# Loading the last seven weight chunks in 32-partition pieces, four in flight, in a hybrid decoder layer

## The chip, the cores and the metric

The kernel runs on 8 NeuronCores of one Trainium2 chip. Each core computes 32 of the 256 positions of the output; there is no traffic between cores, but every core reads all the weights from HBM. The metric is the device time of the slowest core in microseconds, as the median of several runs.

## What is computed

One decoder layer in float32 on x of 256 x 1024: a combined input projection, 8 heads of causal attention with ALiBi beside a gated linear recurrence with its convolution, an output projection, LayerNorm, a squared-ReLU MLP of width 4096, and a second LayerNorm.

```python
proj = einsum('bsd,de->bse', x, w_in)                 # 1024 x 2560
q, k, v, xr, gr = split(proj)
attn = moba_attention(q, k, v)
lru = rg_lru(causal_depthwise_conv(xr)) * gelu(gr)
mix = einsum('bse,ed->bsd', concat([attn, lru]), w_out)   # 1024 x 1024
x = layer_norm(ALPHA * x + mix)
h = square(relu(einsum('bsd,df->bsf', x, w_up) + b_up))   # 1024 x 4096
h = einsum('bsf,fd->bsd', h, w_down) + b_down             # 4096 x 1024
x = layer_norm(ALPHA * x + h)
```

## The kernel before

The weights are cut on the host into 46 chunks of 128 partitions x 2048 float32, 1024 KB each: 10 of w_in, 4 of w_out, 16 of w_up (14 to 29) and 16 of w_down (30 to 45). They go through `ring`, a tile of 17 slots; chunk n lives in slot n % 17.

SP (SyncE) issues every DMA in one queue. It first issues xt (the input), chunk 0, `rows` (biases, gains and a mask, 40 KB, into 4 partitions), and `par` (per-channel parameters, 18 KB), and then chunk after chunk. Before chunk n it waits until TensorE has used chunk n - 17 (`used(n - RING)`). Each chunk has the semaphore of its slot (`slot_in`), which a DMA raises by 16 when it has landed. Only chunk 45 is cut: its first half (512 KB) and then three column ranges of the second (256, 128, 128 KB), each with a semaphore of its own (`last_in`), so that TensorE can start on a part. The last DMA of the queue stores `y`.

TensorE runs the stages in program order. The function that matters here is `down(f)`, for f from 0 to 31: it multiplies h (4096 wide, in `h_t`) by the f-th half of the w_down chunks and accumulates into one PSUM bank, four groups of 32 rows at a time, so 4 matmuls of 32x256 (8 records in the profile) for each f. Two values of f share a chunk: f = 18, 19 use chunk 39, and f = 30, 31 use chunk 45. At each even f it waits for the chunk (`arrived(n)`). After f = 24 to 28, `keep_busy` puts in four identity transposes (L419, "warm block") whose result is not used. Behind the last matmul come `moments` and the second layer norm on VectorE, ScalarE and TensorE, and the store.

Names in the profile: `ring` are the weights, `bank` a PSUM bank, `decay` holds `h_t`, `kt` holds z in the layer norm. L410 is the matmul of `down`, L387 that of `up`, L191 the issue of a chunk, L189 that of a part of chunk 45.

Of the kernel before, what the change touches and what calls it, by code (L numbers as in the profile page):

```python
# [23 lines left out]
P = 128  # L24
# [16 lines left out]
CHUNK = 2048  # L41
RING = 17
BLK = 64
WARM_FROM, WARM_TO, WARM = 24, FF // P - 3, 4
ALPHA = 2.0 ** 0.25
SCALE = DH ** -0.5
# [5 lines left out]
N_CHUNKS = 46  # L52
# [10 lines left out]
def hybrid_layer(nc, xt_d, w_in_d, w_out_d, w_up_d, w_dn_d, gate_d, par_d, rows_d, out_d):  # L63
    with ExitStack() as ctx:
# [3 lines left out]
        def sem(name):  # L68
            return ctx.enter_context(nc.semaphore(name))
# [45 lines left out]


        slot_in = [sem(f"slot_in{n}") for n in range(RING)]
        last_in = [sem(f"last_in{n}") for n in range(1 + len(LAST))]
        xt_in = sem("xt_in")
        par_in, rows_in, gate_in, out_done = sem("par_in"), sem("rows_in"), sem("gate_in"), sem("out_done")  # L120
# [23 lines left out]
        def slot(n):  # L144
            return ring[:, n % RING, :]

        def arrived(n):

            return slot_in[n % RING], 16 * (n // RING + 1)

        def used(n):

            if n < K0:
                return xr_ok, 2 * (n - XR0 + 1)
            if n < Q0:
                return k_ok, 2 * (n - K0 + 1)
            if n < V0:
                return q_ok, 1
            if n < GR0:
                return v_ok, 2  # L160
            if n < OUT0:
                return gr_ok, 1
            if n < UP0:
                return mix_used, n - OUT0 + 1
            if n < DN0:
                return up_used, n - UP0 + 1
            return down_used, n - DN0 + 1
# [4 lines left out]
        @block.sync  # L172
        def _(sy):

            sy.dma_start(xt[:, :, :], xt_d).then_inc(xt_in, 16)
            sy.dma_start(slot(0), w_in_d[0]).then_inc(slot_in[0], 16)
            sy.dma_start(rows, rows_d).then_inc(rows_in, 16)
            sy.dma_start(par[:, :], par_d).then_inc(par_in, 16)
            for n in range(1, N_CHUNKS):
                src = (w_in_d[n] if n < OUT0 else w_out_d[n - OUT0] if n < UP0 else w_up_d[n - UP0] if n < DN0  # L180
                       else w_dn_d[n - DN0])
                if n == RING - 2:
                    sy.wait_ge(spread_ok, N_ROWS // 512)
                if n >= RING:
                    sy.wait_ge(*used(n - RING))
                if n == N_CHUNKS - 1:

                    for h, c in enumerate([slice(0, D)] + [slice(D + G * a, D + G * b) for a, b in LAST]):
                        sy.dma_start(slot(n)[:, c], src[:, c]).then_inc(last_in[h], 16)  # L189
                else:  # L190
                    sy.dma_start(slot(n), src).then_inc(slot_in[n % RING], 16)  # L191
                if n == 1:
                    sy.dma_start(gate_c, gate_d).then_inc(gate_in, 16)
            sy.wait_ge(ln_ok, 2)
            sy.dma_start(out_d, y[:, :]).then_inc(out_done, 16)
            sy.wait_ge(out_done, 16)
# [3 lines left out]
        def _(pool):  # L200
# [23 lines left out]
            for h in range(2):  # L224
                r = slice(h * BLK, (h + 1) * BLK)
                if h == 1:
# [11 lines left out]
        def _(pe):  # L238
# [13 lines left out]
            for j in range(JT):  # L252
                pe.wait_ge(*arrived(XR0 + j // 2))
                if j == 2:
                    pe.wait_ge(spread_w_ok, 3)
                    pe.wait_ge(rows_in, 16)
                    spread_rows(0)
                if j >= 2:
                    pe.wait_ge(xr_out, j - 1)
                channels(XR0 + j // 2, j, bank[j % 2][:, 0:SEQ], xr_ok)  # L260

            def keys(j):
                pe.wait_ge(*arrived(K0 + j // 2))
                if j >= 2:
                    pe.wait_ge(k_out, j - 1)
                channels(K0 + j // 2, j, bank[2 + j % 2][:, 0:SEQ], k_ok)
# [11 lines left out]
            for j in range(JT):  # L278
                pe.wait_ge(conv_ok, j + 1)
                for n in range(2):  # L280
                    i = pe.matmul(bank[(0, 1, 6, 7)[j]][:, n * SEQ:(n + 1) * SEQ], gate_w[:, n, j, :],  # L281
                                  xc[:, j * SEQ:(j + 1) * SEQ], start=True, stop=True)
# [4 lines left out]
            def own_rows(chunk, dst, done):  # L287

                for k in range(KT):
                    if k % 4 == 0:  # L290
                        pe.wait_ge(*arrived(chunk + k // 4))
                    w = slot(chunk + k // 4).rearrange("p (k c) -> p k c", k=4)
                    for g in range(G):
                        i = pe.matmul(dst[g * OWN:(g + 1) * OWN, 0:P], xt[:, k, FIRST_OWN:],  # L294
                                      w[:, k % 4, g * P:(g + 1) * P], start=k == 0, stop=k == KT - 1)
                i.then_inc(done, 1)
# [5 lines left out]
            for k in range(KT):  # L302
                g, b = divmod(k, 2)
                i = pe.matmul(bank[5][g * OWN:(g + 1) * OWN, b * P:(b + 1) * P], xt[:, k, FIRST_OWN:], ident[:, :],
                              start=True, stop=True)
# [19 lines left out]
            for n in range(2):  # L325
                for g in range(G):
                    h = G * n + g
                    i = pe.matmul(bank[2 + n][g * OWN:(g + 1) * OWN, 0:SEQ], qt[:, h, :], kt[:, h // 2, :],  # L328
                                  start=True, stop=True)
# [4 lines left out]
            for n in range(2):  # L334
                pe.wait_ge(prob_ok, n + 1)
                for s in range(2):
                    i = pe.transpose(bank[n][:, s * P:(s + 1) * P], prob[:, n, s * P:(s + 1) * P], ident[:, :])
# [5 lines left out]
            for h in range(HEADS):  # L343
                if h % G == 0:
                    pe.wait_ge(pt_out, h // G + 1)
                r, c = (h % 2) * DH, (h // 2) * OWN
                for s in range(2):
                    i = pe.matmul(bank[2][r:r + DH, c:c + OWN], vs[:, s, h * DH:(h + 1) * DH],  # L348
                                  prob_t[:, h // G, s, (h % G) * OWN:(h % G + 1) * OWN], start=s == 0, stop=s == 1)
# [4 lines left out]
            for n, k in enumerate(OUT_TILES):  # L354
# [5 lines left out]
                for g in range(G):  # L360
                    i = pe.matmul(bank[3][g * OWN:(g + 1) * OWN, 0:QW], cat[:, k, :],  # L361
                                  w[:, n % 2, g * QW:(g + 1) * QW], start=n == 0, stop=n == KT - 1)
# [15 lines left out]
            for b in range(2):  # L378
                i = pe.transpose(bank[0][:, b * P:(b + 1) * P], x1[:, b * P:(b + 1) * P], ident[:, :])
# [17 lines left out]
            def down(f):  # L397

                n, last = DN0 + f // 2, f == FF // P - 1
                if n == N_CHUNKS - 1:  # L400
                    pe.wait_ge(last_in[f % 2], 16)
                elif f % 2 == 0:
                    pe.wait_ge(*arrived(n))
                w = slot(n)[:, (f % 2) * D:(f % 2 + 1) * D]
                u, g0, b = f // 16, f // 4 % 4, f % 4
                for m, (a, c) in enumerate(LAST if last else [(0, QW)]):
                    if m > 0:
                        pe.wait_ge(last_in[1 + m], 16)
                    for g in range(G):
                        i = pe.matmul(bank[1][g * OWN:(g + 1) * OWN, a:c], h_t[:, u, b, g0 * OWN:(g0 + 1) * OWN],  # L410
                                      w[:, G * a + g * (c - a):G * a + (g + 1) * (c - a)], start=f == 0,
                                      stop=last and c == QW)
                if f % 2 == 1:
                    i.then_inc(down_used, 1)
# [14 lines left out]
            for f in range(FF // P):  # L429
                if f == 4:  # L430
                    turn_h(1)
                if f == 16:
                    pe.wait_ge(ht_out, 2)
                down(f)
                if WARM_FROM <= f < WARM_TO:
                    keep_busy(WARM)
# [239 lines left out]
def _layouts(inp):  # L676
# [11 lines left out]
        "gates": np.ascontiguousarray(np.stack([np.asarray(inp["w_rg"])[0], np.asarray(inp["w_ig"])[0]])  # L688
                                      .reshape(2, JT, P, BLK).transpose(2, 0, 1, 3)),
        "par": np.ascontiguousarray(np.concatenate(  # L690
# [41 lines left out]
```

## Time and profile before

| | us |
|---|---|
| median of 3 runs | 162.62 (162.16 to 162.89) |
| the profiled execution | 162.31 |
| its span, slowest core (6) | 160.6 |
| spans of all cores | 157.9 to 160.6 |
| TensorE busy | 122.3 (76% of the span) |
| DMA queue q1 | 49.74 MB, 91.8% of 16 engines' span |

The profile is of the slowest core. The span goes from its first to its last instruction; what the profiled execution took beyond it is start and end around the program. A matmul's end is modelled, so a busy TensorE is not one at its peak. "DMA share" is how busy the core's 16 DMA engines were, and can pass 1 in a short stretch; GB/s is what they moved.

### The profile page before, as it was taken

The numbers are of one execution on the slowest core, as the hardware profiler recorded it, in microseconds if no ns is written. First come the engines' busy times: TensorE is split into PE (matmuls) and PEld (weight loads), VectorE is DVE, ScalarE is ACT, GpSimd is POOL, SyncE is SP. The second block draws the span as 40 slices with busy tenths as digits, with TensorE's granted clock in tenths as the row PEclk, the third lists the DMA queues.
The fourth block names the chain that finished last, engine by engine and source line by source line (L and its number), as shares of the span: only waits on it lengthen the run. The fifth ranks groups of instructions, "written<-read, shape, count | busy, mean of one in ns | idle before, by whom it ended". The sixth has DMA issues, their size and how long they took to land.

```text
span 160.6 us, 2066 instructions; the slowest of 8 cores (157.9 to 160.6 us)
## 1 busy us (share of the span) xinstructions
PE 122.3 (76%) x890; PEld 65.1 (41%) x890; DVE 31.7 (20%) x87; ACT 30.2 (19%) x58; POOL 5.6 (3%) x21
## 2 busy tenths in 40 slices
PE   0029999999999899999669995456745856759971
PEld 0017868568888643456312220012211212214441
DVE  0007029940020466403320300021000000000013
ACT  3000020320499734344110010000100000000010
POOL 7000600000000000000000000000000000000000
PEclk9999999977999999999978987557555555555685
DMA  4999999999999999999999999999999999999500
GB/s 122 239 315 312 345 339 318 353 351 341 347 355 347 331 341 347 331 353 347 326 361 337 312 314 306 345 363 331 324 361 339 351 359 341 337 355 293 195 6 33
DMA packets 7649, 49.87 MB, mean 311 GB/s; under 512 B 980, under 2 KB 1364, under 8 KB 1748
## 3 DMA queue, kind: packets, MB, share of 16 engines
q1 hardware_dynamic: 7640, 49.74, 91.8%
q8 instruction: 7, 0.11, 0.4%
q14 instruction: 2, 0.02, 0.1%
HBM read 49.60 MB, written 0.13 MB: 310 GB/s over the span
## 4 chain that ended last, share of the span: by engine, by line
PE 49%; DMA 43%; SPq 3%; DVE 1%; ACT 1%; issue 1%; DVEq 0%
PE bank L248 21%; DMA ring<-w_dn_dram 20%; DMA ring<-w_up_dram 17%; PE bank L314 9%; DMA ring<-w_in_dram 6%; PE bank L410 4%; PE bank L241 3%; SPq L191 3%; PE bank L419 3%; PE bank L294 2%; PE bank L361 2%; PE bank L281 2%; PE bank L387 1%; PE bank L348 1%; PE bank L328 1%
## 5 line engine op out<-in xcount | busy, mean ns | idle before, releaser
L248 PE MATMUL bank<-xt,ring 128*128 128x256 f32 x128 | 33.3, 425 | 11.2 <-DMA ring<-w_in_dram 11.2
L410 PE MATMUL bank<-ring,decay 128*32 128x256 f32 (+2 forms) x272 | 28.9, 565 | 14.1 <-DMA ring<-w_dn_dram 14.1
L248 PEld LDWEIGHTS bank<-xt,ring 128*128 128x128 f32 x128 | 27.4, 216 | 17.2 <-issue 11.2
L387 PE MATMUL bank<-ring,root 128*32 128x512 f32 x128 | 19.4, 751 | 5.6 <-DMA ring<-w_up_dram 5.1
L410 PEld LDWEIGHTS bank<-ring,decay 128*32 128x32 f32 x272 | 9.3, 147 | 32.6 <-DMA ring<-w_dn_dram 21.7
L314 PE MATMUL bank<-ring,xt 128*128 128x512 f32 x32 | 14.2, 596 | 0.0
L387 PEld LDWEIGHTS bank<-ring,root 128*32 128x32 f32 x128 | 3.9, 124 | 18.7 <-DMA ring<-w_up_dram 9.8
L503 ACT ACTIVATE root<-kt,neg_local 128x256 f32<-128x256 f32 x2 | 1.0, 507 | 46.7 <-DVE neg_local L625 46.7
L661 DVE SCALAR_TENSOR_TENSOR kt<-root,bank 128x256 f32<-128x256 f32 x1 | 0.4, 422 | 46.5 <-PE bank L410 46.5
L314 PEld LDWEIGHTS bank<-ring,xt 128*128 128x128 f32 x32 | 5.9, 191 | 7.1 <-issue 7.1
L515 ACT COPY decay<-bank 128x512 f32<-128x512 f32 x2 | 1.2, 586 | 30.7 <-PE bank L394 30.7
L655 DVE TENSOR_TENSOR gate_r<-bank,spread 128x512 f32<-128x512 f32 x2 | 1.4, 692 | 24.3 <-PE bank L387 24.3
L563 DVE SCALAR_TENSOR_TENSOR xc<-xrp,par,xc 128x256 f32<-128x256 f32 x12 | 5.8, 485 | 0.4
L241 PE MATMUL bank<-ring,spread_w 4*128 4x512 f32 x10 | 4.8, 608 | 0.0
L419 PE MATMUL bank<-ident 128*128 128x128 f32 x20 | 4.7, 375 | 0.0
L419 PEld LDWEIGHTS bank<-ident 128*128 128x128 f32 x20 | 3.0, 188 | 3.4 <-issue 3.4
L454 ACT COPY xrp<-bank 128x256 f32<-128x256 f32 x4 | 1.5, 372 | 14.3 <-PE bank L248 14.3
L294 PE MATMUL bank<-ring,xt 128*32 128x128 f32 x128 | 3.9, 274 | 0.0
L579 DVE TENSOR_TENSOR gate_i<-gate_i,xc 128x1024 f32<-128x1024 f32 x1 | 1.2, 1224 | 13.4 <-ACT gate_i L469 13.4
L294 PEld LDWEIGHTS bank<-ring,xt 128*32 128x32 f32 x128 | 3.4, 110 | 1.1 <-issue 1.1
L361 PE MATMUL bank<-ring,cat 128*32 128x256 f32 x64 | 3.7, 380 | 0.0
L281 PE MATMUL bank<-xc,gate_w 128*128 128x256 f32 x16 | 3.6, 379 | 0.0
(113 smaller groups left out, 79.0 us busy)
## 6 DMA issues: line engine op xcount, KB each, us to landing
ring<-w_up_dram SPq DMA_DIRECT2D x16, 1024.0 KB, 26.0
ring<-w_dn_dram SPq DMA_DIRECT2D x15, 1024.0 KB, 32.8
ring<-w_in_dram SPq DMA_DIRECT2D x10, 1024.0 KB, 21.6
ring<-w_out_dram SPq DMA_DIRECT2D x4, 1024.0 KB, 34.2
xt<-xt_dram SPq DMA_DIRECT2D x1, 1024.0 KB, 6.6
ring<-w_dn_dram SPq DMA_DIRECT2D x1, 512.0 KB, 32.3
prob<-gates_dram SPq DMA_DIRECT2D x1, 256.0 KB, 12.6
ring<-w_dn_dram SPq DMA_DIRECT2D x1, 256.0 KB, 30.9
```

Of the source, the lines that this page charges most:

```text
L191: sy.dma_start(slot(n), src).then_inc(slot_in[n % RING], 16)
L241: pe.matmul(bank[2 + n][:, :], spread_w[:, :], rows[:, 512 * n:512 * (n + 1)], start=True, stop=True).then_inc(spread_ok, 1)
L248: i = pe.matmul(dst, w[:, j % 2, k, :], xt[:, k, :], start=k == 0, stop=k == KT - 1)
L281: i = pe.matmul(bank[(0, 1, 6, 7)[j]][:, n * SEQ:(n + 1) * SEQ], gate_w[:, n, j, :], xc[:, j * SEQ:(j + 1) * SEQ], start=True, stop=True)
L294: i = pe.matmul(dst[g * OWN:(g + 1) * OWN, 0:P], xt[:, k, FIRST_OWN:], w[:, k % 4, g * P:(g + 1) * P], start=k == 0, stop=k == KT - 1)
L314: i = pe.matmul(bank[4 + s][:, :], xt[:, k, s * P:(s + 1) * P], w[:, k % 4, :], start=k == 0, stop=k == KT - 1)
L328: i = pe.matmul(bank[2 + n][g * OWN:(g + 1) * OWN, 0:SEQ], qt[:, h, :], kt[:, h // 2, :], start=True, stop=True)
L361: i = pe.matmul(bank[3][g * OWN:(g + 1) * OWN, 0:QW], cat[:, k, :], w[:, n % 2, g * QW:(g + 1) * QW], start=n == 0, stop=n == KT - 1)
L387: i = pe.matmul(bank[4 + u][g * OWN:(g + 1) * OWN, :], x1_t[:, k % 2, (k // 2) * OWN:(k // 2 + 1) * OWN], w[:, g, :], start=k == 0, stop=k ...
L410: i = pe.matmul(bank[1][g * OWN:(g + 1) * OWN, a:c], h_t[:, u, b, g0 * OWN:(g0 + 1) * OWN], w[:, G * a + g * (c - a):G * a + (g + 1) * (c ...
L419: pe.transpose(bank[7][:, 0:P], ident[:, :], ident[:, :])
L563: V.scalar_tensor_tensor(dst, xrp[:, j, t:t + SEQ], par[:, c:c + 1], bias_t[:, j, :] if t == 0 else dst, ALU.mult, ALU.add).then_inc(conv_ ...
```

## The change

The chunks 39 to 44 are no longer one DMA each but four, of 32 partitions x 2048 each (256 KB), numbered i = 0 to 23 over the six chunks. Eight new semaphores (`tail_in`) take turns. Before SP issues piece i it waits until piece i - 4 has landed. Chunk 45 keeps its four parts, but the first is issued only when piece 21 has landed and the second when piece 23 (the last) has. TensorE waits for the four pieces of a chunk before its first matmul on it.

```diff
+TAIL, PIECES, AHEAD, TAIL_SEMS = 39, 4, 4, 8
...
+        def piece_arrived(i):
+
+            return tail_in[i % TAIL_SEMS], 16 * (i // TAIL_SEMS + 1)
...
                 if n == N_CHUNKS - 1:
+                    last_piece = (N_CHUNKS - 1 - TAIL) * PIECES
 
                     for h, c in enumerate([slice(0, D)] + [slice(D + G * a, D + G * b) for a, b in LAST]):
+                        if h == 0:
+                            sy.wait_ge(*piece_arrived(last_piece - AHEAD + 1))
+                        if h == 1:
+                            sy.wait_ge(*piece_arrived(last_piece - 1))
                         sy.dma_start(slot(n)[:, c], src[:, c]).then_inc(last_in[h], 16)
+                elif n >= TAIL:
+
+                    for q in range(PIECES):
+                        i = (n - TAIL) * PIECES + q
+                        r = slice(q * P // PIECES, (q + 1) * P // PIECES)
+                        if i >= AHEAD:
+                            sy.wait_ge(*piece_arrived(i - AHEAD))
+                        sy.dma_start(slot(n)[r], src[r]).then_inc(tail_in[i % TAIL_SEMS], 16)
                 else:
                     sy.dma_start(slot(n), src).then_inc(slot_in[n % RING], 16)
...
                 if n == N_CHUNKS - 1:
                     pe.wait_ge(last_in[f % 2], 16)
+                elif n >= TAIL and f % 2 == 0:
+                    for q in range(PIECES):
+                        pe.wait_ge(*piece_arrived((n - TAIL) * PIECES + q))
                 elif f % 2 == 0:
                     pe.wait_ge(*arrived(n))
```

On SP, the end of the queue before, with what each issue waits for (`up_used`: TensorE is done with an older w_up chunk; the group of 14 ends with chunk 44):

```order
L191 DMA ring<-w_dn_dram 128x2048 [waits up_used] x14
L189 DMA ring<-w_dn_dram 128x1024 [waits up_used]
L189 DMA ring<-w_dn_dram 128x512
L189 DMA ring<-w_dn_dram 128x256 x2
L195 DMA out_dram<-y 128x256 [waits ln_ok]
```

The same place after, from chunk 38 to the second piece of chunk 41, and then from the last piece of chunk 44:

```order
L210 DMA ring<-w_dn_dram 128x2048 [waits up_used] x8
L208 DMA ring<-w_dn_dram 32x2048 [waits up_used]
L208 DMA ring<-w_dn_dram 32x2048 x3
L208 DMA ring<-w_dn_dram 32x2048 [waits tail_in0,up_used]
L208 DMA ring<-w_dn_dram 32x2048 [waits tail_in1]
L208 DMA ring<-w_dn_dram 32x2048 [waits tail_in2]
L208 DMA ring<-w_dn_dram 32x2048 [waits tail_in3]
L208 DMA ring<-w_dn_dram 32x2048 [waits tail_in4,up_used]
L208 DMA ring<-w_dn_dram 32x2048 [waits tail_in5]
```

```order
L208 DMA ring<-w_dn_dram 32x2048 [waits tail_in3]
L200 DMA ring<-w_dn_dram 128x1024 [waits tail_in5,up_used]
L200 DMA ring<-w_dn_dram 128x512 [waits tail_in7]
L200 DMA ring<-w_dn_dram 128x256 x2
```

Six issues have become 24, all but the first four behind a landing.

On TensorE, the matmuls of chunks 41 and 42 before:

```order
L410 MATMUL bank1<-ring,decay 32x256 [waits slot_in7]
L410 MATMUL bank1<-ring,decay 32x256 x7
L410 MATMUL bank1<-ring,decay 32x256 [waits slot_in8]
L410 MATMUL bank1<-ring,decay 32x256 x3
L419 MATMUL bank7<-ident 128x128 x4
```

and after:

```order
L432 MATMUL bank1<-ring,decay 32x256 [waits tail_in2,tail_in3,tail_in1,tail_in0]
L432 MATMUL bank1<-ring,decay 32x256 x7
L432 MATMUL bank1<-ring,decay 32x256 [waits tail_in6,tail_in7,tail_in5,tail_in4]
L432 MATMUL bank1<-ring,decay 32x256 x3
L441 MATMUL bank7<-ident 128x128 x4
```

The matmuls and their order are the same; one wait has become four.

## Rows read from the trace of the kernel before

**Rows 1.** The cores: span and mean granted TensorE clock.

```profile
core 4: 157.9 us, clock 0.807
core 5: 159.3 us, clock 0.808
core 6: 160.6 us, clock 0.799
```

**Rows 2.** The page, 40 slices of 4.0 us each: DMA busy tenths and GB/s.

```profile
DMA  4999999999999999999999999999999999999500
GB/s 122 239 315 312 345 339 318 353 351 341 347 355 347 331 341 347 331 353 347 326 361 337 312 314 306 345 363 331 324 361 339 351 359 341 337 355 293 195 6 33
```

**Rows 3.** Windows of core 6, last stage; last three columns PEclk, DMA share, GB/s.

```profile
core 6: us, PE busy (x) PEld busy (x) DVE busy (x) ACT busy (x) POOL busy (x), PEclk, DMA share, GB/s
105.00:120.00 15.00, 9.73 (x76) 3.08 (x76) 1.38 (x2) 0.58 (x1) 0.00 (x0) 0.57 1.00 345
...
145.00:149.00 4.00, 4.00 (x28) 1.74 (x24) 0.00 (x0) 0.00 (x0) 0.00 (x0) 0.50 0.95 284
...
150.00:151.00 1.00, 1.00 (x8) 0.73 (x12) 0.00 (x0) 0.00 (x0) 0.00 (x0) 0.69 0.59 214
151.00:152.00 1.00, 1.00 (x12) 0.48 (x4) 0.00 (x0) 0.00 (x0) 0.00 (x0) 0.81 0.15 59
152.00:153.00 1.00, 1.00 (x12) 0.39 (x11) 0.00 (x0) 0.00 (x0) 0.00 (x0) 0.81 0.18 56
153.00:154.00 1.00, 1.00 (x12) 0.56 (x14) 0.00 (x0) 0.00 (x0) 0.00 (x0) 0.81 0.03 9
```

**Rows 4.** The chain that ended last, core 6: start us, us, what.

```profile
1.24 9.81 DMA ring<-w_in_dram
...
78.16 27.27 DMA ring<-w_up_dram
...
111.97 32.76 DMA ring<-w_dn_dram
144.74 0.04 issue
144.78 1.08 PE bank L410 x8
...
157.99 0.48 DVE y L640
```

**Rows 5.** TensorE in order of time, core 6: start us, us, what, [idle before <-releaser].

```profile
133.00 1.94 PE L410 MATMUL bank<-ring,decay 128*32 128x256 f32 x16 [0.85 <-DMA ring<-w_dn_dram]
...
135.96 1.93 PE L410 MATMUL bank<-ring,decay 128*32 128x256 f32 x16 [1.02 <-DMA ring<-w_dn_dram]
...
138.78 1.94 PE L410 MATMUL bank<-ring,decay 128*32 128x256 f32 x16 [0.89 <-DMA ring<-w_dn_dram]
...
142.25 1.94 PE L410 MATMUL bank<-ring,decay 128*32 128x256 f32 x16 [1.54 <-DMA ring<-w_dn_dram]
...
144.78 1.08 PE L410 MATMUL bank<-ring,decay 128*32 128x256 f32 x8 [0.60 <-DMA ring<-w_dn_dram]
...
148.90 1.08 PE L410 MATMUL bank<-ring,decay 128*32 128x256 f32 x8
...
153.46 1.79 PE L410 MATMUL bank<-ring,decay 128*32 128x256 f32 x40
```

**Rows 6.** SP's issues in order of time, core 6.

```profile
1.71 0.37 SPq L177 DMA_DIRECT2D ring<-rows_dram  x1
```

**Rows 7.** DMA issues, core 6: KB each, us from issue to landing.

```profile
out_dram<-y SPq DMA_DIRECT2D x1, 128.0 KB, 1.7
```

**Rows 8.** Windows of the start, core 6, columns as in rows 3.

```profile
8.00:8.50 0.50, 0.00 (x0) 0.00 (x0) 0.00 (x0) 0.00 (x0) 0.00 (x0) 1.00 1.18 426
...
10.00:10.50 0.50, 0.00 (x0) 0.00 (x0) 0.00 (x0) 0.00 (x0) 0.00 (x0) 1.00 0.70 183
```

**Rows 9.** Windows of the start, core 0, columns as in rows 3.

```profile
10.50:11.00 0.50, 0.00 (x0) 0.00 (x0) 0.00 (x0) 0.00 (x0) 0.00 (x0) 1.00 1.08 194
11.00:11.50 0.50, 0.00 (x0) 0.00 (x0) 0.00 (x0) 0.00 (x0) 0.00 (x0) 1.00 0.67 197
11.50:12.00 0.50, 0.00 (x0) 0.00 (x0) 0.00 (x0) 0.00 (x0) 0.00 (x0) 1.00 1.17 442
```

More of the change, by code:

```diff
@@ L117, in hybrid_layer @@
         slot_in = [sem(f"slot_in{n}") for n in range(RING)]
+        tail_in = [sem(f"tail_in{n}") for n in range(TAIL_SEMS)]
         last_in = [sem(f"last_in{n}") for n in range(1 + len(LAST))]
```

## The prediction

> **What bounds the kernel now.** I read four views, in this order. First the cores: the slowest is core 6 with 160.6 us, the others lie between 157.9 and 159.5, and all cores run the same program [rows 1]. The profiled execution took 162.31 us, so 1.71 us lie around the span; it is 0.3 us under the median of 162.62, well inside the spread of the three runs, and I sum against it. Then the 40 slices and the windows: from 8 us to about 149 us the DMA engines are busy without a gap, and the queue moves some 306 to 363 GB/s [rows 2]; in the down projection it is 345 GB/s over 15 us [rows 3]. One chunk is 1024 KB, 1.049 MB, so a chunk takes 1.049 / 345 = 3.04 us. Third, the chain that ended last: from 78 us on it is DMA into the ring, then TensorE from 144.78 us to the end of the down matmuls, then the last layer norm [rows 4]. Fourth, TensorE's order of time: chunks 38 to 42 start at 133.00, 135.96, 138.78, 142.25 and 144.78, each after a wait for its DMA [rows 5]. From 144.78 on TensorE waits for nothing: it works through the eight half-chunks of chunks 42 to 45, the first five each with a warm block of identity transposes, and its last 40 matmul records end at 153.46 + 1.79 = 155.25. So before the change the last chunks are loaded *just* ahead of their use: chunk 42's landing sets the end, the 10.5 us of matmuls behind it hide chunks 43 to 45, and 160.60 - 155.25 = 5.35 us of norm and store follow.
>
> The same windows show a straggler. From 150 to 154 us the queue moves 214, 59, 56 and 9 GB/s [rows 3]: most engines have finished, and two or three of the 16 still work for some 3 us. That is the thing a limit on what is in flight could cure, because a chunk counts as arrived only when the slowest engine has delivered.
>
> **The change, part by part.**
>
> *TensorE.* Its matmuls and their order stay; before six matmuls one wait becomes four. All but the last of the four are met by the time the last is, so the cost is what "issue" shows between a landing and the matmul, 0.04 us [rows 4]; six of those, all hidden while chunks are late. I cost it at nothing; if not hidden it is 0.2 us.
>
> *SP.* Six issues of 1024 KB become 24 of 256 KB, and the issue in one wait order is now: piece i waits for piece i - 4, the large part of chunk 45 for piece 21, the rest of it for piece 23. An issue that nothing holds up takes 0.37 us (L177, [rows 6]); one is due every 0.76 us at 345 GB/s, so the queue itself keeps up. Behind each waiting issue stand only the later pieces and the store of y, which waits for the last norm anyway. Nobody but TensorE's down matmuls waits for the pieces.
>
> *The window.* When piece i lands, three pieces, 3 x 0.76 = 2.28 us of work, are still queued. The nearest row for the round trip is the store of y, 1.7 us for 128 KB [rows 7], of which 0.37 us is moving the bytes at 345 GB/s: 1.3 us without them. 1.3 is under 2.28, so the window by itself should not starve the engines, with 0.9 us to spare for jitter. At the start of the tail the gap is real for the early engines: piece 0 lands for the slowest engine about a quarter chunk after chunk 38, 133.00 + 0.76 = 133.8, and piece 4 starts to move at 133.8 + 1.3, about 135.0. By then the fast engines have emptied their four pieces and the straggler has nearly caught up; everything restarts level at 135.0, and chunk 39 costs nothing extra.
>
> *The rate of a 32-partition piece.* This is the term that decides, and no row of before shows such a transfer. The bounds: a whole 128-partition chunk gives 345 GB/s, and half microseconds of it 426 and more [rows 8, 9]. The other end is the only transfer with few partitions, the 40 KB `rows` DMA into four partitions, issued right behind chunk 0 and so due when that is in, at 11.05 on core 6 [rows 4]. At that place the whole queue drops to 183 GB/s on core 6, and to 194 and 197 on core 0, while the half microseconds around it reach 426 and 442 [rows 8, 9]: a 40 KB transfer costs the queue some 150 KB, (345 - 190) GB/s over 1 us, four times its own bytes. The `par` transfer, 18 KB in all and so made of small packets, goes beside it, so the drop is not its alone. Still it says that where the bytes go matters, not only how many. All 16 engines now write the same 32 partitions, four pieces in turn. I take half of core 6's best rate, 426 / 2 = 213 GB/s, since the low row is nearer in kind (few partitions) than the high one; the ends for the range are 183 and 345. At 213 GB/s a chunk takes 4.92 us.
>
> The Trainium skill has a rule that bears on this (SBUF — State Buffer, section on Door 1, the DMA port swizzle): partitions 0 to 31 reach only 8 of the 16 DMA ports of SBUF, as do 32 to 63, and it gives 189 GB/s for 32 partitions against 328 for 128 at 1 MiB. By that figure, as an estimate, a chunk would take 5.55 us and the sum below come to 173.1 us. The drop at the `rows` transfer agrees in direction; no row here shows the 32-partition case itself.
>
> *The sum.* Chunks 40 to 44: 135.0 + 5 x 4.92 = 159.6 us. Chunk 45, again over all partitions, 512 KB of it already queued: + 3.04 = 162.6. The last 64 columns of matmuls, + 0.3 (eight of the short ones at about 0.04): TensorE ends at 162.9 instead of 155.25. Its own work no longer shows: a chunk of two half-chunks with their warm blocks takes 148.90 - 144.78 = 4.1 us at a granted clock of 0.50, the 1.2 GHz level [rows 3, 5], under 4.92. So + 7.65 us; span 160.6 + 7.65 = 168.25, + 1.71 = 170.0 us. With 183 GB/s it is 5.73 a chunk, + 4.1: 174.1. Where engines drift apart by two pieces they write different partitions; if that lifts the rate to 280 GB/s (3.75 us) it is 170.0 - 5.9 = 164.1.
>
> **Rivals.**
>
> *A, pieces at full rate and the straggler cured* (ends on the other side). With 345 GB/s chunk 42 lands at 135.0 + 3 x 3.04 = 144.1 instead of 144.74, and the matmuls behind it still hide the rest (last landing 135.0 + 6 x 3.04 = 153.3, end 154.6): 161.7. If engines kept level save most of the straggler's 3 us on every chunk, chunk 42 and the last landing come up to 2.5 us sooner: 159.8. I price it at 160.8. It decides where the rate of a piece is above about 330 GB/s and the round trip under 2.28 us. For it: 59, 56 and 9 GB/s in the last windows. Against: the drop beside the four-partition transfer.
>
> *B, pieces at full rate but the window too short.* Each piece must now be delivered by the slowest of 16 engines before the fourth behind it is even issued. If jitter makes a round of four pieces 3.8 us instead of 3.04, chunk 44 lands at 135.0 + 19.0 = 154.0, the last bytes at 157.0, and the time is 157.3 + 5.35 + 1.71 = 164.4 us. For it: only 0.9 us of slack against a straggler of 3 us. Against: that straggler speeds up while the others are held.
>
> *C, the change does nothing in the tail*, because TensorE hides the last chunks: the 10.5 us are cover for chunks 43 to 45 only, so a slower 40 to 42 comes through at once. This holds the forecast only if the rate is near 345; it is the weak form of A, at 162.3 us.
>
> **How the numbers follow.** Forecast, half rate: 0.66, with a range of its own of 164.1 to 174.1. A: 0.13. B: 0.12. C: 0.09. A measurement of this kernel can tell some 0.5% (0.8 us) from no change. Faster by more than that is A, 0.13; within it C, 0.09; slower the forecast and B, 0.78. The range must hold 8 in 10: 162.5 to 174.0 takes in nearly all of the forecast, B, and some of C, and leaves A out. The predicted time is the forecast's, 170.0.
>
> **What would show each step.** In the windows from 135 to 160 us the rate should stand near 213 GB/s with the DMA share still near 1; 345 there means A or C, and about 280 with a share clearly below 1 means B. TensorE should start chunks 40 to 44 some 4.9 us apart, wait before each, and wait again for the last parts of chunk 45; the 256 KB issues should take about 5 us to land in the steady part, against under 3.5 for A. The end behind TensorE should stay 5.35 us. The prediction fails if engines fall into two groups that write different partitions, or if the drop at 10 to 11.5 us was the small packets' doing.

## The result, and the profile after

The changed kernel takes 175.7 us (175.64 to 175.79, 4 runs) against 162.7 us before (162.16 to 162.89, 4 runs): a ratio of 1.0815, interval 1.0783 to 1.0847, 13.0 us slower. The forecast was 170.0 us with a range up to 174.0. The side was right, the size was not. In some executions the cores of one die run slower than the others; the ratios here leave such executions out and the medians do not, which matters below for e3, e4, e5 and e10 (one of four each), e6 (two of four) and e1 (three of four, so that it has no ratio).

The page of the changed kernel has this row, which answers to the GB/s of [rows 2]; a slice is 4.35 us:

```profile
GB/s 143 256 310 297 348 343 326 358 348 331 356 335 343 337 348 341 352 343 326 339 320 307 348 330 358 307 356 343 324 320 162 170 224 218 213 222 185 209 40 30
```

Up to the thirtieth slice, 130 us, it is the old kernel. Then the rate falls to half, and from 139 us on it stays at about two thirds of what it was. The windows of the slowest core, core 1 (last three columns PEclk, DMA share, GB/s; they answer to [rows 3]), split the tail into four stretches:

```profile
127.00:130.00 3.00, 2.07 (x21) 0.59 (x16) 0.00 (x0) 0.00 (x0) 0.00 (x0) 0.50 1.04 341
130.00:133.00 3.00, 1.15 (x12) 0.19 (x4) 0.00 (x0) 0.00 (x0) 0.00 (x0) 0.50 0.98 161
133.00:136.00 3.00, 0.89 (x12) 0.51 (x16) 0.00 (x0) 0.00 (x0) 0.00 (x0) 0.50 0.50 128
...
136.00:152.00 16.00, 6.85 (x60) 2.20 (x52) 0.00 (x0) 0.00 (x0) 0.00 (x0) 0.50 0.99 217
...
160.00:164.00 4.00, 2.43 (x24) 1.13 (x23) 0.00 (x0) 0.00 (x0) 0.00 (x0) 0.81 0.78 139
164.00:168.00 4.00, 1.76 (x36) 0.62 (x32) 0.00 (x0) 0.00 (x0) 0.00 (x0) 0.80 0.45 152
```

Read the last two columns together. From 130 to 133 us the engines are busy and yet move only 161 GB/s. From 133 to 136 half of them have nothing to do. From 136 on they are all busy again (0.99) at 217 GB/s, for 16 us and more. At the end, 160 to 168, they are idle part of the time once more. A low rate at a full share says that each engine is slow; a low rate at a low share says that work is missing. Both are here, in different stretches. How low the rate falls from 130 to 133 us differs between the cores, from 161 on this one to 216; the rate from 136 to 152 us differs little, 212 to 224.

In the thin stretches about two of the 16 engines still deliver while the others have nothing: the share is 0.12 from 135.5 to 136.5 us, and again 0.12, at 33 GB/s, from 166.0 to 167.5 us, the last before the end. The straggler that the change might have cured is still there.

The chain that ended last (it answers to [rows 4]) counts the same in chunks, since each link is an issue of SP and the landing it leads to, one round of four pieces:

```profile
107.20 30.30 DMA ring<-w_dn_dram
...
137.52 5.83 DMA ring<-w_dn_dram
...
143.37 4.75 DMA ring<-w_dn_dram
...
148.14 4.77 DMA ring<-w_dn_dram
...
152.93 4.76 DMA ring<-w_dn_dram
...
157.71 4.31 DMA ring<-w_dn_dram
...
162.03 5.13 DMA ring<-w_dn_dram
...
167.21 1.15 PE bank L432 x24
```

And TensorE in order of time (it answers to [rows 5]; L432 is the matmul that was L410): chunks 38 to 42 start at 135.11, 137.64, 143.49, 148.26 and 153.04, and now it also waits for chunks 43 to 45, which its own work had hidden before.

```profile
135.11 1.93 PE L432 MATMUL bank<-ring,decay 128*32 128x256 f32 x16 [3.97 <-DMA ring<-w_dn_dram]
137.64 1.93 PE L432 MATMUL bank<-ring,decay 128*32 128x256 f32 x16 [0.59 <-DMA ring<-w_dn_dram]
143.49 1.93 PE L432 MATMUL bank<-ring,decay 128*32 128x256 f32 x16 [3.91 <-DMA ring<-w_dn_dram]
148.26 1.94 PE L432 MATMUL bank<-ring,decay 128*32 128x256 f32 x16 [2.84 <-DMA ring<-w_dn_dram]
153.04 1.08 PE L432 MATMUL bank<-ring,decay 128*32 128x256 f32 x8 [2.85 <-DMA ring<-w_dn_dram]
...
167.21 1.10 PE L432 MATMUL bank<-ring,decay 128*32 128x128 f32 x24 [1.28 <-DMA ring<-w_dn_dram]
```

### The profile page after: what moved, and what is told of

Its sections match the earlier page's. It is cut to its first block, busy times and chain, and to the rows that moved or that the text cites. A ratio compares the mean times of both kernels' runs of the same rounds, so it can differ in the third digit from the quotient of the medians.

```text
span 174.0 us, 2102 instructions; the slowest of 8 cores (171.4 to 174.0 us)
## 1 busy us (share of the span) xinstructions
PE 123.6 (71%) x890; PEld 65.6 (38%) x890; DVE 31.7 (18%) x87; ACT 30.2 (17%) x58; POOL 5.6 (3%) x21
## 4 chain that ended last, share of the span: by engine, by line
DMA 54%; PE 39%; SPq 3%; DVE 1%; ACT 1%; issue 1%; DVEq 0%
DMA ring<-w_dn_dram 34%; PE bank L267 19%; DMA ring<-w_up_dram 14%; PE bank L333 8%; DMA ring<-w_in_dram 6%; PE bank L260 3%; PE bank L313 2%; SPq L208 2%; PE bank L300 2%; PE bank L380 1%; SPq L210 1%; PE bank L406 1%; PE bank L432 1%; PE bank L367 1%; PE bank L347 1%
## 5 line engine op out<-in xcount | busy, mean ns | idle before, releaser
L432 PE MATMUL bank<-ring,decay 128*32 128x256 f32 (+2 forms) x272 | 30.2, 575 | 26.8 <-DMA ring<-w_dn_dram 26.8
L267 PE MATMUL bank<-xt,ring 128*128 128x256 f32 x128 | 33.0, 423 | 11.5 <-DMA ring<-w_in_dram 11.5
L432 PEld LDWEIGHTS bank<-ring,decay 128*32 128x32 f32 x272 | 9.4, 147 | 46.5 <-issue 29.7
L406 PE MATMUL bank<-ring,root 128*32 128x512 f32 x128 | 18.9, 737 | 4.8 <-DMA ring<-w_up_dram 4.4
```

The source lines that it names most:

```text
L267: i = pe.matmul(dst, w[:, j % 2, k, :], xt[:, k, :], start=k == 0, stop=k == KT - 1)
L406: i = pe.matmul(bank[4 + u][g * OWN:(g + 1) * OWN, :], x1_t[:, k % 2, (k // 2) * OWN:(k // 2 + 1) * OWN], w[:, g, :], start=k == 0, stop=k ...
```

## The experiments

The change does two things at once: it writes 32 partitions at a time, and it allows four pieces in flight. Theory P says the first is what is slow, theory W the second. All times are medians, each with its ratio to the kernel before on the same chip. The runs were made on different chips, so differences between two of them are taken by their ratios, times 162.7 us. GB/s and DMA share are of the window from 136 to 152 us of one core, in most rows the slowest; over the eight cores the rate spreads by up to 55 GB/s. In the rows with 163 to 165 us the loading runs out towards the end of this window, as it does in the kernel before, which has two windows for comparison.

| run | piece | in flight | us | ratio (interval) | GB/s | DMA share |
|---|---|---|---|---|---|---|
| before | 128 x 2048 | no limit | 162.7 | | 347 (125 to 141), 305 (136 to 152) | 1.00, 0.92 |
| changed | 32 partitions | 4 | 175.7 | 1.082 (1.078 to 1.085) | 217 | 0.99 |
| e2 | 32 partitions | no limit | 172.8 | 1.063 (1.056 to 1.070) | 234 | 1.03 |
| e4 | 64 partitions | no limit | 173.4 | 1.064 (1.055 to 1.072) | 229 | 1.02 |
| e9 | 32, halves in turn | no limit | 170.3 | 1.049 (1.041 to 1.058) | 259 | 1.02 |
| e6 | 32 partitions | 8 | 175.4 | 1.069 (1.058 to 1.080) | 228 | 1.02 |
| e7 | 32, every fourth | 4 | 170.5 | 1.051 (1.043 to 1.058) | 239 | 0.80 |
| e1 | 512 columns | 4 | 176.7 | none | 244 | 0.87 |
| e3 | 512 columns | no limit | 167.1 | 1.025 (1.016 to 1.034) | 296 | 0.98 |
| e10 | 512 columns, block | 4 | 171.9 | 1.056 (1.047 to 1.066) | 253 | 0.89 |
| e12 | 512 columns, block | 8 | 165.4 | 1.016 (1.012 to 1.020) | 292 | 0.94 |
| e11 | 512 columns, block | no limit | 163.4 | 1.005 (1.001 to 1.008) | 312 | 1.01 |
| e13 | whole chunk | 2 | 163.7 | 1.007 (1.004 to 1.010) | 278 | 0.89 |
| e5 | 32 partitions | 4, not for chunk 45 | 174.5 | 1.072 (1.065 to 1.079) | | |

By its ratio e6 is about 174 us, and e4 about 173. The four executions of e1 took 174.7 to 180.0 us.

### Column pieces with the window (e1)

```diff
-                        r = slice(q * P // PIECES, (q + 1) * P // PIECES)
+                        c = slice(q * CHUNK // PIECES, (q + 1) * CHUNK // PIECES)
...
-                        sy.dma_start(slot(n)[r], src[r]).then_inc(tail_in[i % TAIL_SEMS], 16)
+                        sy.dma_start(slot(n)[:, c], src[:, c]).then_inc(tail_in[i % TAIL_SEMS], 16)
```

> The same 24 pieces of 256 KB, the same window of four, the same waits of TensorE, but a piece is 512 columns of all 128 partitions in place of 32 partitions. Theory P (all 16 engines writing the same 32 partitions is what is slow): the queue keeps over 300 GB/s in the tail, TensorE starts chunks 41 to 43 some 3.0 to 3.3 us apart, time 162 to 165 us. Theory W (the window is what is slow, each round of four pieces is limited by its round trip): rounds of 4.7 us stay, time 174 to 176 us.

It took 176.7 us, about what W expected (174 to 176), and taken alone it would have killed P. But its share says 0.87 (0.80 to 0.88 over the cores), where the changed kernel has 0.99 (0.93 to 1.00): it is slow in another way. The same time from two different causes is why the next three runs were needed.

### The pieces without the window (e2)

```diff
-TAIL, PIECES, AHEAD, TAIL_SEMS = 39, 4, 4, 8
+TAIL, PIECES, AHEAD, TAIL_SEMS = 39, 4, 4, 24
...
-                        if h == 0:
-                            sy.wait_ge(*piece_arrived(last_piece - AHEAD + 1))
-                        if h == 1:
-                            sy.wait_ge(*piece_arrived(last_piece - 1))
...
-                        if i >= AHEAD:
-                            sy.wait_ge(*piece_arrived(i - AHEAD))
```

> The same 24 pieces of 32 partitions, but SP waits for no landing, neither before the pieces nor before chunk 45 (24 semaphores in place of 8). Theory P: 4.7 to 4.8 us a chunk stay; what goes is the stretch at the start of the tail in which fast engines stand idle (161 and 128 GB/s) and the late issue of chunk 45, together 4 to 6 us, so 169 to 172 us. Theory W: back to 162 to 164 us.

172.8 us, with no wait at all. The windows of its core 1, from 130 us on:

```profile
130.00:133.00 3.00, 1.14 (x12) 0.20 (x4) 0.00 (x0) 0.00 (x0) 0.00 (x0) 0.50 1.00 156
133.00:136.00 3.00, 1.04 (x12) 0.67 (x16) 0.00 (x0) 0.00 (x0) 0.00 (x0) 0.50 0.99 224
136.00:152.00 16.00, 6.69 (x59) 2.06 (x50) 0.00 (x0) 0.00 (x0) 0.00 (x0) 0.50 1.03 234
```

The 156 GB/s at 130 us and the low steady rate are still there, so they are the pieces' own. The idle stretch from 133 to 136 us, share 0.50, is gone (0.99), so that was the window's. The engines never lack work here and still deliver two thirds of 347 GB/s: writing 32 neighbouring partitions is slow by itself, and costs 10.3 us (0.0631 x 162.7).

P had expected 169 to 172 us, with 4 to 6 us won back from the two idle stretches; by the ratios it is 3.0 us. TensorE of core 1, chunks 38 to 42, shows where they are not:

```profile
134.96 1.94 PE L425 MATMUL bank<-ring,decay 128*32 128x256 f32 x16 [3.82 <-DMA ring<-w_dn_dram]
139.65 1.94 PE L425 MATMUL bank<-ring,decay 128*32 128x256 f32 x16 [2.76 <-DMA ring<-w_dn_dram]
144.21 1.93 PE L425 MATMUL bank<-ring,decay 128*32 128x256 f32 x16 [2.62 <-DMA ring<-w_dn_dram]
148.74 1.94 PE L425 MATMUL bank<-ring,decay 128*32 128x256 f32 x16 [2.60 <-DMA ring<-w_dn_dram]
153.20 1.08 PE L425 MATMUL bank<-ring,decay 128*32 128x256 f32 x8 [2.53 <-DMA ring<-w_dn_dram]
```

The changed kernel had 135.11, 137.64, 143.49, 148.26 and 153.04: the idle stretch that the window makes at 133 to 136 us delays none of these chunks. The chain of e2 has chunk 44 landing at 162.01 us, as in the changed kernel, and from there the two differ:

```profile
128.50 33.52 DMA ring<-w_dn_dram
162.01 0.14 issue
...
163.70 2.76 PE bank L425 x40
```

TensorE ends the down matmuls at 166.46 us, 1.9 us before the changed kernel's 168.36. The medians over the eight cores say the same: chunk 42 starts at 151.7 us in e2 and 151.6 in the changed kernel, and the down matmuls end at 163.7 and 166.7. So in the changed kernel the window costs 3.0 us, all of it behind the start of chunk 42.

### Column pieces without the window (e3)

The edits of e1 and e2 together.

> Control: column pieces of 256 KB without the window. Both theories: within 1 us of before (162.7). A time above 164 would mean that packets of 2 KB in place of 8 KB, or 24 semaphores and 18 more issues, cost something by themselves.

167.1 us, where both theories said under 164. The control failed, so e1 was not clean: a column piece reads 2 KB out of each source row of 8 KB, and something in this form of piece costs 4 us even with no wait. The chunk had to be read another way.

### Blocks: the same reads, written to all partitions (e10, e11, e12)

The host lays out chunks 39 to 44 so that a piece is a contiguous block of 256 KB in HBM, the block that the changed kernel's piece also reads, but it goes to 512 columns of all 128 partitions.

```diff
                         r = slice(q * P // PIECES, (q + 1) * P // PIECES)
+                        c = slice(q * CHUNK // PIECES, (q + 1) * CHUNK // PIECES)
...
-                        sy.dma_start(slot(n)[r], src[r]).then_inc(tail_in[i % TAIL_SEMS], 16)
+                        sy.dma_start(slot(n)[:, c], src[r].rearrange("r (a c) -> (r a) c", a=4)).then_inc(tail_in[i % TAIL_SEMS], 16)
...
+        chunk = shared["w_dn"][m].reshape(32, 4, PIECES, CHUNK // PIECES)
+        shared["w_dn"][m] = chunk.transpose(2, 0, 1, 3).reshape(P, CHUNK)
```

e10 keeps the window of four, e11 has none, e12 has eight pieces in flight (`AHEAD` 8).

> The window of four as in the changed kernel and the same 256 KB blocks read from HBM, each block contiguous, but written as 512 columns of all 128 partitions (the weights of chunks 39 to 44 are laid out for that on the host; packets of 2 KB). It takes the scattered reads out of the column pieces. If the window alone costs: the DMA share stays under 0.9 and rounds take 3.6 to 4.4 us, time 168 to 172 us. If the column pieces were slow by their scattered reads: share near 1, rounds of 3.0 to 3.3 us, time 162 to 165 us.

> The same blocks without any window. If the size of the packets and the number of transfers cost nothing: 162 to 163.5 us. If the column pieces without window (167.1 us) were slow because of 2 KB packets or 24 issues and not because of scattered reads: 166 to 168 us again.

> Eight blocks of 256 KB in flight, each written to all 128 partitions. With four it was 171.9 us at rounds of 4.2 us, without a window 163.4. If a round is set by what is in flight over the time that one needs (1.05 MB in 4.2 us), eight give more than the 345 GB/s that the memory gives and the loss nearly goes: 163.5 to 165.5 us. If each wait on the slowest of 16 engines costs by itself, however much is queued: 168 to 171 us.

All three came out as one branch said: 171.9, 163.4 and 165.4 us. e11 is the control that holds: 24 transfers with 2 KB packets cost under 1 us. It reads the same blocks as e2, also without waits, and differs from it in the partitions written (and in the size of the packets), so it is also the cleanest measure of P: 9.5 us by the ratios. The window alone, on pieces that are otherwise harmless, costs 8.4 us by the ratios (e10 against e11), and with twice as much in flight 1.8 (e12). Of e10's loss only 2.9 us are there when chunk 42 starts (medians of the cores, 148.1 against 145.2 us); the rest comes behind it, where chunk 45 is held back. The chain of e10 on its core 1, the slowest, shows rounds of four pieces:

```profile
136.56 3.88 DMA ring<-w_dn_dram
140.46 4.34 DMA ring<-w_dn_dram
144.82 4.24 DMA ring<-w_dn_dram
149.08 4.42 DMA ring<-w_dn_dram
153.51 2.91 DMA ring<-w_dn_dram
156.44 6.36 DMA ring<-w_dn_dram
```

A round is the time from the issue of a piece to its landing, because the issue of the fourth piece behind it hangs on that. The last row is the late part of chunk 45. The DMA issues of e10 give the median of a round:

```profile
ring<-w_dn_dram SPq DMA_DIRECT2D x25, 256.0 KB, 4.3
```

With 1.049 MB in flight and 4.3 us from issue to landing the queue moves about 1.049 / 4.3 = 244 GB/s, and its window says 253, share 0.89 (227 to 253 and 0.89 to 0.97 over the cores):

```profile
136.00:152.00 16.00, 8.61 (x68) 3.21 (x68) 0.00 (x0) 0.00 (x0) 0.00 (x0) 0.50 0.89 253
```

In e12, with 2.1 MB in flight, the same row is:

```profile
ring<-w_dn_dram SPq DMA_DIRECT2D x25, 256.0 KB, 7.4
```

7.4 us gives 283 GB/s by the same division (292 in its window). So the time to land is not a constant of the transfer: it grows with what is queued ahead of it.

### Sixty-four partitions (e4)

```diff
-TAIL, PIECES, AHEAD, TAIL_SEMS = 39, 4, 4, 8
+TAIL, PIECES, AHEAD, TAIL_SEMS = 39, 2, 4, 12
```

without any wait, as in e2.

> Pieces of 64 neighbouring partitions (512 KB, two to a chunk), no window. If 0 to 63 reach no more of the memory's write side than 0 to 31: 225 to 240 GB/s in the tail as with pieces of 32, time 171.5 to 174 us. If the rate grows with the number of partitions in a transfer: over 300 GB/s, 162 to 166 us.

173.4 us and 229 GB/s over 16 us on its slowest core:

```profile
136.00:152.00 16.00, 5.88 (x52) 2.15 (x56) 0.00 (x0) 0.00 (x0) 0.00 (x0) 0.50 1.02 229
```

Twice the partitions in a transfer, and no more rate than the 234 of 32 (228 to 239 GB/s over the cores, against 230 to 251 in e2). Between 32 and 64 it is not the number of partitions that counts, and not the size of the transfer either. This is what the Trainium skill says (SBUF — State Buffer, Door 1, the DMA port swizzle): 0 to 31 and 0 to 63 reach the same 8 of the 16 ports, and the trace agrees, 234 and 229 GB/s. The page's own figures, 189 and 196 GB/s, are lower than those here.

### The halves in turn, and every fourth partition (e9, e7)

e9 is e2 with the pieces of a chunk in another order:

```diff
                         i = (n - TAIL) * PIECES + q
+                        q = (0, 2, 1, 3)[q]
```

> Pieces of 32 partitions without a window, in the order 0, 2, 1, 3 in place of 0, 1, 2, 3, so that lower and upper half of the partitions alternate from piece to piece. If the two halves have separate paths and engines that are a piece apart no longer meet, the rate rises above 229 GB/s, to 250 or more, time 166 to 171 us. If all engines stay in step: 172 to 173.5 us as without it.

The rate went from 234 to 259 GB/s (share 1.02; 255 to 265 over the cores, against 230 to 251 in e2) and the time to 170.3 us: the bytes, sizes and sources are those of e2, only the order differs. So neighbouring pieces of the same half hinder each other, and pieces of different halves less. It is a part of the way only. That most engines stay in step and still meet in one half would explain the rest; no run shows it.

e7 keeps the window and takes partitions q, q + 4, q + 8 and so on as piece q:

```diff
-                        r = slice(q * P // PIECES, (q + 1) * P // PIECES)
+                        r = slice(q, P, PIECES)
```

> As the changed kernel, window included, but piece q holds the partitions q, q + 4, q + 8 and so on: again 32 partitions and 256 KB, spread over the whole height. If what is slow is that 32 neighbouring partitions share few paths into the memory (P in its port form): rounds of four pieces get shorter than 4.7 us, in the best case 3.1, time 164 to 171 us. If any set of 32 partitions is slow (few partitions at a time): 174 to 177 us.

170.5 us, in the range of the port form: 32 partitions again, yet 5 us faster than 32 neighbours. Its window shows that what is left is the other cause, since the share is down to 0.80 (0.80 to 0.93 over the cores):

```profile
136.00:152.00 16.00, 7.01 (x60) 2.68 (x52) 0.00 (x0) 0.00 (x0) 0.00 (x0) 0.57 0.80 239
```

It also ends near e10, which has the window and nothing else (171.9 us). The records of single packets in these traces say the same without any sum. From 137 to 152 us an 8 KB packet took, as the median, 599 ns in the changed kernel, 567 in e2, 591 in e4, 507 in e9, and 309 in e7, which is what it took in the kernel before (309, from 125 to 141 us). Neighbouring partitions nearly double the time of each packet; 32 partitions spread over the height do not. And the 2 KB packets took 84 ns both in e10 and in e11: the window does not slow a packet, it leaves engines without one.

### Eight pieces of 32 partitions (e6), and chunk 45 let go (e5)

e6 has `AHEAD` 8. e5 drops the two waits before chunk 45.

> The changed kernel with eight pieces of 32 partitions in flight in place of four. The steady rate is set by the 32 partitions (229 GB/s without any window), so it should rise only from 217 to about 229 GB/s; the idle stretch at the start of the tail shrinks, since early engines have twice the work queued. Expected 172.5 to 174.5 us, between the changed kernel (175.7) and no window (172.8). If the window is what holds the rate, it would fall to 166 to 169 us.

> The changed kernel without the two waits before chunk 45; the window on the 24 pieces stays. If the late issue of chunk 45 costs the 2 us by which the last stretch was longer than forecast: 173 to 174 us, and the last landing 3.0 to 3.5 us after the last piece. If those waits cost nothing because the queue is full anyway: 175.7 us.

e6, by its ratio about 174 us, has 228 GB/s at a share of 1.02, near the rate of e2: with 32 partitions the window holds the steady rate down only a little. e5 comes to 174.5 us, 1.6 us under the changed kernel by the ratios, but its interval ends where the other begins. The waits before chunk 45 cost something like that, shown no better than so; the comparison with e2 above puts the loss at the same place.

### Whole chunks, two in flight (e13)

```diff
-TAIL, PIECES, AHEAD, TAIL_SEMS = 39, 4, 4, 8
+TAIL, PIECES, AHEAD, TAIL_SEMS = 39, 1, 2, 4
...
                         if h == 0:
-                            sy.wait_ge(*piece_arrived(last_piece - AHEAD + 1))
-                        if h == 1:
-                            sy.wait_ge(*piece_arrived(last_piece - 1))
+                            sy.wait_ge(*piece_arrived(last_piece - AHEAD))
```

> No pieces: chunks 39 to 44 stay whole (1024 KB, 128 partitions), at most two in flight; chunk 45 waits for chunk 43. This is the aim of the change (keep the engines level) without its two costs. If levelling the engines is worth anything, the straggler's 3 us at the end shrink and it is 160.5 to 162 us; if what is gained by it is lost again by engines that wait, 162.5 to 165 us.

163.7 us, ratio 1.007 (1.004 to 1.010): no gain from a limit in flight, even without small pieces. In the window from 136 to 140 us the share of its core 3 is 0.69, where the kernel before has 1.00:

```profile
136.00:140.00 4.00, 2.92 (x28) 0.79 (x20) 0.00 (x0) 0.00 (x0) 0.00 (x0) 0.57 0.69 250
```

Whatever levelling may save, engines without work lose it again; whether the engines were in fact level was not measured. No version tried is faster than the kernel before.

## Why the prediction was right in its cause and short in its size

The measured time is 5.7 us above the forecast and 1.7 above its range. Two terms of the sum were too small, by 3.4 and 3.0 us; with one of them alone the time would have stayed inside the range.

**"Everything restarts level at 135.0, and chunk 39 costs nothing extra": wrong, and 3.4 us too early.** This is the first of the two steps that failed. The forecast had chunk 40 in at 135.0 + 4.92 = 139.9; it came at 143.35. The gap that the forecast looked at, the wait for piece 0, is not the reason, because e2 has no wait and gets chunk 40 no sooner (TensorE starts it at 144.21, here at 143.49). What was put at nothing is the slow writing itself. The pieces of chunk 39 are written by the early engines while others are still on chunk 38, and the whole queue falls to 161 GB/s at a share of 0.98 (156 in e2): TensorE got chunk 38 at 135.1 instead of about 132. e11, whose pieces go to all partitions, keeps 323 to 348 GB/s in the same 3 us. Then chunk 39 needs the time of any other 32-partition chunk, whether its engines wait in between or not.

**Chunk 45 in 3.04 us, matmuls behind it 0.3 us: too short by 3.0 us.** This is the second step that failed. From 162.01 to TensorE's end at 167.21 + 1.15 = 168.36 it took 6.35 us. The share is 0.78 and then 0.45 in the windows after 160 us: the first part waits for piece 21 and the rest for piece 23, so half of the chunk is issued only when the queue has nearly run dry, and the last bytes hang on about two engines. In e2, without these waits, the same stretch is 166.46 - 162.01 = 4.45 us, so the waits are 1.9 us of the 3.0. The other 1.1 would have been missing anyway: in e2 TensorE waits for nothing behind chunk 44 and needs the 4.45 us for its own matmuls on chunks 44 and 45, which the forecast had taken to be hidden.

**"The window by itself should not starve the engines": wrong as a rule, and paid for at the end.** It set a fixed 1.3 us against 2.28 us of queued work, as if all engines drained evenly. e10 measures the whole trip at 4.3 us where 3.04 would do, and the window's price alone at 8.4 us; e12 shows the trip growing to 7.4 us with twice the queue, so a fixed part of 1.3 us was the wrong model. That the slowest of 16 engines is what holds a landing is seen at the start and the end of the tail (share 0.12 while a landing is due); for the rounds between it is argued. Rival B had this mechanism and priced the whole at 164.4 us with a round of 3.8 us; e10, which is that case, took 171.9. Its round was under by 0.5 us, and it charged nothing for the late issue of chunk 45. And B stood beside the forecast as an either-or, although nothing keeps both causes from acting. In the changed kernel the 32 partitions hid most of it: a chunk takes about 4.3 us in e10 and 4.5 in e2, so until chunk 42 the writing is the tighter of the two, and the window added 3.0 us, not 8.4.

**The rate of a 32-partition piece: right in size and cause, by a guess that was partly lucky.** The forecast took 213 GB/s and 4.92 us a chunk. Measured: 217 GB/s, and from the end of chunk 40 at 143.35 us to the end of chunk 44 at 162.01 four chunks, 4.67 us each. That is 1.0 us less than forecast over the four. The 256 KB issues took 4.8 us to land as the median, where the forecast said about 5. e2, e4, e9, e7 and the packet times show that the cause is where the bytes are written. But 213 was half of a half-microsecond peak at a share of 1.18, and the pieces alone reach 230 to 251 GB/s (e2).

**The row of the small transfer [rows 8, 9]** pointed the right way, but it was no proof. Two of its three low rows have a share of 0.70 and 0.67, so there a third of the engines' time was missing work and not slow writing; and core 1, whose rows were not shown, has 264, 348 and 246 GB/s from 10.0 to 11.5 us, no such drop. The small packets beside it remain, and no run took them apart. What the runs show stands on its own.

**The end, 5.35 us: 0.3 us short.** It took 174.0 - 168.36 = 5.64 us. The six short matmuls of the last norm ran at a granted clock of 0.50, the 1.2 GHz level, after TensorE had stood waiting for chunk 45; before, it was 0.78 over the same work, from 155.8 to 157.4 us.

The sum closes: 168.25 - 1.0 + 3.4 + 3.0 + 0.3 = 173.95 us for the span, measured 174.0.

**The waits and issues costed at nothing: right.** The chain shows 0.02 to 0.04 us between a landing and the next issue, and e11, which has all 24 issues and TensorE's four waits a chunk, is 0.7 us from before by its ratio.

**Rival A, the straggler cured: not seen.** In the changed kernel the straggler is still there at 166.0 to 167.5 us, and e13, a limit without small pieces, is 0.7% slower than before. Rival C, no change in the tail, fell with the 13.0 us.

By the ratios the two causes by themselves are + 10.3 us (e2) and + 8.4 us (e10 against its control e11); together they are + 13.3. They overlap up to chunk 42, and what the window adds comes at the end of the tail.

## What to carry to other kernels

When a limit on transfers in flight is considered, compare the bytes in flight over the *loaded* time from issue to landing with the rate that is needed; the time of a lone transfer says little. Here 1 MB in flight cost 8.4 us and 2 MB 1.8 (e10, e12). If a load has to be cut, cut it along the free dimension of a tile, from contiguous source blocks, rather than by partitions. Where a change makes two costs possible, ask where each binds before making them rivals: an idle stretch in the profile costs only what it delays, and here the one at 133 to 136 us delayed nothing. And look at the last transfers by themselves, for nothing hides them.

## What the runs showed that was not expected

Column pieces that read 2 KB out of source rows of 8 KB took 167.1 us without any wait (e3), and the same pieces from contiguous blocks 163.4 us (e11): 3.3 us by the ratios for the way the source is read, at equal packet size and number. With the window e1 took 174.7 to 180.0 us and e10 170.9 to 174.8, a difference of the same kind. Why was not tried.
